# A hybrid encoder block on eight cores: another order of the front's middle

**Profile.** How to read it: one execution, slowest core, us unless ns; L and a number is a source line. 1 busy time by engine, 2 the same in 40 slices (tenths; PEclk the granted TensorE clock), 3 DMA queues, 4 the chain that set the end, 5 groups by cost and what they waited for, 6 DMA issues and landing times.

```text
span 1189.0 us, 17479 instructions; the slowest of 8 cores (1180.3 to 1189.0 us)
## 1 busy us (share of the span) xinstructions
PE 1111.4 (93%) x5308; PEld 480.4 (40%) x5308; DVE 582.2 (49%) x723; ACT 537.9 (45%) x709; POOL 177.2 (15%) x331
## 2 busy tenths in 40 slices
PE   1498899899999999999989999999999999999996
PEld 0243344333443333444434444444444434444442
DVE  5617864698856555535454343111744543433113
ACT  1546475899999999322641111113222621111112
POOL 1115410000110000321111111111111111111101
PEclk9999999999999999999999999999999989999998
DMA  9984130001433221997435455455993445545523
GB/s 170 179 210 89 27 61 9 10 18 18 66 49 66 36 36 27 149 190 131 72 56 86 72 75 76 67 76 94 203 214 66 72 71 80 79 72 73 72 35 141
DMA packets 69317, 100.98 MB, mean 85 GB/s; under 512 B 20976, under 2 KB 28656, under 8 KB 69232
## 3 DMA queue, kind: packets, MB, share of 16 engines
q0 software_dynamic: 41024, 68.99, 37.9%
q1 hardware_dynamic: 27776, 30.10, 9.6%
q10 hardware_dynamic: 432, 0.79, 0.2%
HBM read 153.21 MB, written 8.39 MB: 136 GB/s over the span
## 4 chain that ended last, share of the span: by engine, by line
PE 86%; ACT 5%; issue 2%; DVE 2%; DMA 2%; SPq 1%; POOLq 0%; ACTq 0%; POOL 0%; DVEq 0%
PE psb L1043 24%; PE psb L817 20%; PE psb L1056 13%; PE psb L945 9%; PE psb L963 8%; PE psb L880 5%; PE psb L924 3%; DMA U<-x_t 2%; ACT U L1152 2%; PE psb L974 1%; ACT xha L1152 1%; PE psb L850 1%; PE psb L991 1%; DVE hT L1287 1%; PE psb L822 1%
## 5 line engine op out<-in xcount | busy, mean ns | idle before, releaser
L1152 ACT ACTIVATE U<-psb 128x1024 bf16<-128x1024 f32 x171 | 169.6, 1021 | 10.2 <-PE psb L945 9.3
L945 PE MATMUL psb<-U,KV 128*128 128x512 bf16 x512 | 151.6, 377 | 8.0 <-ACT xha L1152 4.0
L1088 ACT ACTIVATE tt<-psb 128x512 f32<-128x512 f32 x93 | 55.3, 597 | 212.6 <-PE psb L1043 119.5
L1403 DVE RECIPROCAL tt<-psb 64x512 f32<-64x512 f32 x32 | 107.4, 3355 | 76.9 <-PE psb L963 76.5
L1043 PE MATMUL psb<-U,KV 128*128 128x512 bf16 x640 | 141.8, 383 | 0.0
L1425 DVE SCALAR_TENSOR_TENSOR U<-psb,small,U 128x512 f32<-128x512 f32 x64 | 48.0, 750 | 152.3 <-PE psb L1056 125.8
L963 PE MATMUL psb<-U,KV 128*128 128x512 bf16 x342 | 101.5, 378 | 0.4 <-ACT U L1152 0.4
L1043 PE MATMUL psb<-U,wr 128*128 128x512 bf16 x432 | 96.4, 384 | 2.9 <-DVE tt L1445 2.9
L1043 PEld LDWEIGHTS psb<-U,KV 128*128 128x128 bf16 x640 | 63.4, 99 | 77.9 <-issue 4.2
L1152 ACT ACTIVATE xha<-psb 128x1024 bf16<-128x1024 f32 x85 | 86.7, 1020 | 4.0 <-PE psb L945 3.8
L1088 ACT ACTIVATE wq<-psb 128x512 f32<-128x512 f32 x50 | 29.8, 597 | 116.3 <-PE psb L1043 77.3
(11 more groups left out here) (191 smaller groups left out, 1467.4 us busy)
## 6 DMA issues: line engine op xcount, KB each, us to landing
KV<-w_gu_c POOLq DMA_DIRECT2D x44, 256.0 KB, 4.6
U<-x_t SPq DMA_DIRECT2D x32, 256.0 KB, 5.8
wr<-w_ada_c POOLq DMA_DIRECT2D x32, 256.0 KB, 5.8
U<-x_t SPq DMA_DIRECT2D x16, 512.0 KB, 17.1
out<-U SPq DMA_DIRECT2D x29, 256.0 KB, 3.7
wr<-w_gu_c POOLq DMA_DIRECT2D x28, 256.0 KB, 4.7
KV<-w_ada_c POOLq DMA_DIRECT2D x4, 1024.0 KB, 30.7
KV<-w_gate_c POOLq DMA_DIRECT2D x16, 256.0 KB, 6.8
```

The costliest lines, as they stand in the source:

```text
L945: m = e.matmul(bank(2 * (N % 2) + i), kT[:, hd, kt * 128:(kt + 1) * 128], qT[:, hd, :], start=True, stop=True)
L1088: e.activation(out=tiles[i], in_=bank(T.bank[label][0]), func=AF.Tanh, scale=0.5).then_inc(s[sem], 1)
L1152: e.activation(out=pT[N % NPT], in_=PSB[N % 2][:, :], func=AF.Exp, scale=ATTN_SCALE).then_inc(s["exp"], 1)
L1403: e.reciprocal(out=rec[o, :], in_=b[dn, lo:lo + 512]).then_inc(s["rc"], 1)
```

**Starting point.**

| what | value |
|---|---|
| time, median of three runs | 1191.01 us (1189.46 to 1259.74) |
| the profiled execution: its own time | 1190.58 us |
| its span | 1189.0 us on the slowest core (1180.3 to 1189.0 over eight) |
| granted TensorE clock, mean of each core | 0.989 to 0.995 |
| TensorE busy | 1111.4 us, 93% of the span |
| VectorE busy | 582.2 us, 49% |
| ScalarE busy | 537.9 us, 45% |
| GpSimd busy | 177.2 us, 15% |
| chain that ended last | TensorE 86%, ScalarE 5%, VectorE 2%, transfers 2% |

**Computes.**

```python
h = rms_norm(x, g_norm_mix) * (1.0 + scale_m) + shift_m      # scale, shift from silu(c) @ w_ada + b_ada
q_a, kv_a, k_rope, conv_in, gate_logits = split(h @ w_in)     # 256 | 128 | 32 | 1024 | 2048
q = rms_norm(q_a, g_q_a) @ w_q_up                             # 8 heads, 64 + 32 (rotary)
kv = rms_norm(kv_a, g_kv_a) @ w_kv_up                         # 8 heads, keys 64 + values 64
y_a = attention(q, kv, rope(k_rope)) @ w_attn_o
u, u_gate = split(conv_in)                                    # 512 channels each
z = silu(layer_norm(depthwise_conv31(u * sigmoid(u_gate))))
merged = sigmoid(g_a) * y_a + sigmoid(g_b) * (z @ w_conv_out)
x = x + gate_m * (merged @ w_out)
h2 = rms_norm(x, g_norm_ffn) * (1.0 + scale_f) + shift_f
x = x + gate_f * ((silu(h2 @ w_gate) * (h2 @ w_up)) @ w_down) # width 2816
return rms_norm(x, g_final)
```

**Modification.** The squares of x are written where the normed input of the same chunk comes later (`hT`), for all groups, and no ring or semaphore is kept for them. The two sines are put among the squares of group 0. The gated pairs are ordered by group rather than by weight, the pieces of the norms are spread among them, and the diagonal tiles are begun sooner. 24 small matmuls on a constant tile, whose output is overwritten, are put ahead of the first pair. The first projection waits for the normed input in two steps of four chunks, some transfers wait for another event, and the shuffles of groups 2 and 3 go group by group.

```diff
--- before.py
+++ after.py
@@ -142,7 +142,7 @@
 
     def xs(g, cs):
         for c in cs:
-            square(("xs", g, c), g != 1 or c < 4)
+            square(("xs", g, c), False)
         do("xs", g, cs)
 
     def xm(g, cs):
@@ -150,24 +150,27 @@
             if c == 0:
                 t.use(("xst", g), turn["n"] % 8)
                 turn["n"] += 1
-            event = t.full(("xst", g)) if c == 7 else t.up("sts")
-            if g != 1 or c < 4:
-                t.ends("sq", t.at[("ring", ("xs", g, c))], event)
         do("xm", g, cs)
 
     def xr(g):
         t.mark(("xr", g), "rs")
         F.append(("xr", g))
 
-    def pairs(g, cs, between=None):
-        for c in cs:
-            out(("cu", g, c))
-            if between:
-                between()
-            out(("ug", g, c))
-            n = t.ring("t", ("ug", g, c), NT)
-            t.ends("t", n, t.free(("cu", g, c)))
-            do("glu", g, (c,))
+    def products(g, c, between=None):
+        out(("cu", g, c))
+        if between:
+            between()
+        out(("ug", g, c))
+
+    def gated(g, c):
+        n = t.ring("t", ("ug", g, c), NT)
+        t.ends("t", n, t.free(("cu", g, c)))
+        do("th", g, (c,))
+        do("glu", g, (c,))
+
+    def pair(g, c, between=None):
+        products(g, c, between)
+        gated(g, c)
 
     def kva(g):
         square(("kva", g))
@@ -209,6 +212,8 @@
     for c in range(8):
         xs(0, (c,))
         xm(0, (c,))
+        if c in (3, 6):
+            F.append(("sine", c // 4))
     xr(0)
     do("xn", 0, range(8))
     t.use(("mods", 0), turn["n"] % 8)
@@ -218,74 +223,81 @@
     xs(1, range(8))
     xm(1, range(8))
     xr(1)
+    F.append(("warm",))
     do("xn", 1, range(8))
     do("h", 1, range(8))
-    for c in range(4):
-        pairs(0, (c,))
-        if c == 3:
-            xm(2, range(4))
-            xs(2, range(4, 8))
-        pairs(1, (c,))
-        if c == 2:
-            xs(2, range(4))
-    xm(2, range(4, 8))
+    pair(0, 0)
+    pair(0, 1)
+    pair(1, 0)
+    pair(1, 1)
+    pair(0, 2)
+    xs(2, range(8))
+    pair(1, 2)
+    xm(2, range(8))
     xr(2)
-    do("xn", 2, range(8))
-    for a in (0, 2):
-        b = a + 1
-        kva(a)
-        kva(b)
-        rmsk(a)
-        kr(a)
-        rmsk(b)
-        if a == 0:
-            do("h", 2, range(8))
-        kr(b)
-        if a == 0:
-            xs(3, range(4))
-            out(("qa", 0, 0))
-            xm(3, range(4))
-            xs(3, range(4, 8))
-            out(("qa", 0, 1))
-            xm(3, range(4, 8))
-            xr(3)
-            qs(0, 0)
-            qs(0, 1)
-        else:
-            qa(a, 0)
-            qa(a, 1)
-        small("kn", a, (0,))
-        qst(a)
-        small("kn", a, (1,))
-        if a == 0:
-            pairs(2, (0,))
-            do("xn", 3, range(4))
-            small("kn", 0, (2, 3))
-            small("v", 0, (0, 1))
-            do("xn", 3, range(4, 8))
-            small("v", 0, (2, 3))
-            do("h", 3, range(4))
-            qa(1, 0)
-            qa(1, 1)
-            pairs(2, (1,), lambda: qst(1))
-            do("h", 3, range(4, 8))
-            do("dg", 0, (0, 1))
-            small("kn", 1, (0, 1))
-            n = 2
-            for i, (g, c) in enumerate(((3, 0), (3, 1), (2, 2), (2, 3), (3, 2), (3, 3))):
-                pairs(g, (c,))
-                do("dg", 0, range(n, n + 2))
-                n += 2
-                if i == 1:
-                    small("kn", 1, (2, 3))
-                elif i > 2:
-                    small("v", 1, {3: (0,), 4: (1,), 5: (2, 3)}[i])
-        else:
-            qa(3, 0)
-            small("kn", 2, (2,))
-            qa(3, 1)
-            small("kn", 2, (3,))
-            small("v", 2, range(4))
+    products(0, 3)
+    do("xn", 2, range(4))
+    gated(0, 3)
+    do("xn", 2, range(4, 8))
+    pair(1, 3)
+    do("h", 2, range(8))
+    do("dg", 0, (0,))
+    kva(0)
+    kva(1)
+    rmsk(0)
+    kr(0)
+    rmsk(1)
+    kr(1)
+    do("dg", 0, (1, 2, 3))
+    qa(0, 0)
+    qa(0, 1)
+    xs(3, range(8))
+    pair(2, 0, lambda: qst(0))
+    pair(2, 1)
+    do("dg", 0, (4,))
+    xm(3, range(8))
+    xr(3)
+    small("kn", 0, (0, 1))
+    products(2, 2)
+    do("xn", 3, range(8))
+    gated(2, 2)
+    do("h", 3, range(8))
+    small("kn", 0, (2, 3))
+    small("v", 0, (0, 1))
+    pair(2, 3)
+    small("v", 0, (2, 3))
+    do("dg", 0, (5, 6))
+    qa(1, 0)
+    qa(1, 1)
+    pair(3, 0, lambda: qst(1))
+    do("dg", 0, (7, 8))
+    small("kn", 1, (0, 1))
+    pair(3, 1)
+    do("dg", 0, (9, 10))
+    small("kn", 1, (2, 3))
+    small("v", 1, (0,))
+    pair(3, 2)
+    do("dg", 0, (11, 12))
+    small("v", 1, (1, 2))
+    pair(3, 3)
+    do("dg", 0, (13,))
+    small("v", 1, (3,))
+    kva(2)
+    kva(3)
+    rmsk(2)
+    kr(2)
+    rmsk(3)
+    kr(3)
+    qa(2, 0)
+    qa(2, 1)
+    small("kn", 2, (0,))
+    qst(2)
+    small("kn", 2, (1,))
+    qa(3, 0)
+    small("kn", 2, (2,))
+    qa(3, 1)
+    small("kn", 2, (3,))
+    small("v", 2, range(4))
     for i in range(2):
         t.rings["w"][i] = t.full(("qa", NG - 1, i))
     for k in range(16):
...
@@ -656,8 +668,8 @@
 
         def sqt(label):
 
-            if label[0] == "xs" and label[1] == 1 and label[2] >= 4:
-                return zst[1][:, label[2] - 4, :]
+            if label[0] == "xs":
+                return hT[:, label[2], gcol(label[1])]
             return sq[T.tile[("sq", label)][0]]
 
         def shuffle(e, g, half, blocks, moved):
@@ -699,14 +711,13 @@
                 if g == 2:
                     e.wait_ge(s["win4"], 16)
                 else:
-                    e.wait_ge(s["wv"], 16)
+                    e.wait_ge(s["win0"], 16)
                 for c in range(8):
                     e.wait_ge(s["xh"], 8 * (g - 2) + c + 1)
                     e.dma_start(out=xs[g % 2][:, c, :], in_=x_d[c, :, gcol(g)]).then_inc(s["xl%d" % (8 * (g % 2) + c)], 16)
             for a in (0, 2):
-                for half in range(2):
-                    for g in (a, a + 1):
-                        shuffle(e, g, half, (0, 1), "zsa")
+                for i in range(4):
+                    shuffle(e, a + (i // 2 if a else i % 2), i % 2 if a else i // 2, (0, 1), "zsa")
                 keys(a)
                 keys(a + 1)
 
@@ -747,7 +758,7 @@
             e.wait_ge(s["xl10"], 16)
             for i in (1, 5, 2, 6, 3, 7, 4, 8, 0):
                 if i == 0:
-                    e.wait_ge(s["xl5"], 32)
+                    e.wait_ge(s["xl3"], 32)
                 e.dma_start(out=win9[:, i, :, :], in_=win_d[i]).then_inc(s["win%d" % i], 16)
             e.dma_start(out=wkr, in_=wkr_d).then_inc(s["wkr"], 16)
             e.dma_start(out=wkn, in_=wkn_d).then_inc(s["wkn"], 16)
@@ -758,9 +769,8 @@
             e.dma_start(out=wcv, in_=wcv_d).then_inc(s["wcv"], 16)
             e.dma_start(out=wq, in_=wq_d).then_inc(s["wq"], 16)
             for a in (0, 2):
-                for half in range(2):
-                    for g in (a, a + 1):
-                        shuffle(e, g, half, (2, 3), "zsb")
+                for i in range(4):
+                    shuffle(e, a + (i // 2 if a else i % 2), i % 2 if a else i // 2, (2, 3), "zsb")
             load(("mod", 16), wada_d[16])
             load(("mod", 17), wada_d[17])
             for j in range(18, 48):
@@ -861,8 +871,13 @@
                         begin(("xst", g))
                     b, full = T.bank[("xst", g)][0], s["fl%d" % T.bank[("xst", g)][0]]
                     need(T.at[("sq", ("xs", g, c))])
-                    e.matmul(bank(b), ones[:, :], sqt(("xs", g, c)), start=(c == 0),
-                             stop=(c == 7)).then_inc(s["sts"] if c < 7 else full, 1)
+                    m = e.matmul(bank(b), ones[:, :], sqt(("xs", g, c)), start=(c == 0), stop=(c == 7))
+                    if c == 7:
+                        m.then_inc(full, 1)
+                elif kind == "warm":
+                    b = begin(("cu", 0, 0))[0]
+                    for _ in range(24):
+                        e.matmul(bank(b)[:, 0:128], ones[:, :], ones[:, :], start=True, stop=True)
                 elif kind == "mods0":
                     b, _ = begin(("mods", 0))
                     for j in range(16):
@@ -875,8 +890,8 @@
                         e.wait_ge(s["win%d" % i], 16)
                     b, full = begin(label)
                     for k in range(8):
-                        if kind == "cu" and label[2] == 0:
-                            e.wait_ge(s["hw"], 8 * g + k + 1)
+                        if kind == "cu" and label[2] == 0 and k % 4 == 0:
+                            e.wait_ge(s["hw"], 8 * g + k + 4)
                         m = e.matmul(bank(b), win9[:, i, k, :], hT[:, k, gcol(g)], start=(k == 0), stop=(k == 7))
                     m.then_inc(full, 1)
                 elif kind == "kva":
@@ -1100,10 +1115,10 @@
                     c = label[2]
                     e.wait_ge(s["xl%d" % (8 * (g % 2) + c)], 16 * (g // 2 + 1))
```

(13 more changed lines are left out.)

**Effect.** The edit saved 1.1% of the run time.

The kernel after takes 1176.86 us (median of four runs, 1176.42 to 1178.08), beside 1190.89 us for the kernel before in the same comparison. The ratio is 0.9888, with a 95% interval of 0.9868 to 0.9907: 13.3 us of 1190.9 by the ratio, 14.0 us by the medians. That is within 2%, clear of the measurement's uncertainty, and about twice the 6.9 us that was forecast.

What follows compares the result with a forecast made beforehand. TensorE was taken to bound the stretch; of 8.3 us idle and 3.5 us of lowered clock, 11.8 us in all, about 7 us would come back, sines and small matmuls adding nothing: 1184 us, range 1177 to 1191 us.

Steps and rivals of the forecast that it cites:

- TensorE bounds the stretch where the change acts: Between 60 and 70 us TensorE is busy 10.00 of 10.00 us, with 48 matmuls of about 0.21 us each.
- Earlier sines give nothing: At the start, sooner sines advance the first norm but not the two transfers that hold TensorE; counted as nothing.
- The 24 small matmuls only move the slow start and count as zero: Ahead of the first projections: 43 matmuls took 12.34 us, not 9.0, a slow start merely moved; counted as zero.
- About 7 of the 11.8 us of waits and slow matmuls come back: Between 90 and 140 us: 8.3 us idle plus 3.5 us of lowered clock, about 7 us won by pairs between pieces.
- Those 11.8 us come from work put in short dependent pieces: Around 90 to 125 us, squares, sums, the root and the key norm were said to cause the whole 11.8 us.
- Table switches fall on ScalarE, which has room: In the middle, added table switches fall on ScalarE, busy 6.3 to 6.7 of 10 us; no loss counted.
- The feared loss: Group 0's pairs need weights about 3 us earlier, diagonal tiles join DVE's chain: gain given back, ending near 1193 us.

**Why the forecast had the way right and half the size.**

The main cause of the outcome is the order in which the three engines walk the front's middle. With that order alone put back, and all else of the change kept, the kernel took 1191.30 us, ratio 1.0007 [0.9997, 1.0017] to before: the gain of 14.0 us was gone. That the order gives the gain with nothing else of the change was not run; as written it needs the squares in a place of their own. Point by point:

- TensorE bounds the stretch where the change acts: right. From the first projection to the first convolution TensorE did the same 435 weight loads in 112.19 us before and 98.57 us after (core 0), and what was shortened there reached the end: the first convolution starts 13.5 us sooner on the mean of the cores, and the stages behind it are about as long as before (1022.8 and 1022.5 us on the slowest core of each).
- Earlier sines give nothing: right as far as the whole opening shows it. The first projection starts at 51.98 us before, at 52.38 us after, and at 51.90 us in the kernel after without its small matmuls, where core 0 waited 1.72 us for the transfer of its weights. The sines were not moved alone.
- The 24 small matmuls only move the slow start and count as zero: right. Ahead of the projections they take 2.31 us on core 0, 0.096 us each for a quarter of the columns; the projections take 0.43 us each at the slow pace and 0.22 us at the fast one, so they run mostly at the slow pace. With them the first 51 projections take 11.17 us, without them the first 12 take 4.62 us. But they delay the first projection, and what is left is too small to measure: 1177.10 us without them, 1176.86 us with them, and 1190.72 us for the kernel before with them alone (ratio 1.0007).
- About 7 of the 11.8 us of waits and slow matmuls come back: this is the step that failed, a term mis-sized. What could be won was sized about right. Between the first projection and the first convolution core 0 of before was idle for 9.6 us, as against 8.3 forecast, and the slow matmuls of the middle cost 3.4 us by the granted clock (0.97 over 112.19 us), as against 3.5. But nearly all of it came back and not six tenths. On core 0 idle time fell by 7.0 us and busy time by 6.65 us. About 2.7 us of the latter belong to the first projections (15 matmuls in 5.97 us, where 0.22 us each would make 3.3 us), which the small matmuls relieved at the price of a later start. That leaves about 7.0 + 4.0 = 11 us for the middle, where 7 were forecast. The other cores had more to give: on the mean of the eight, idle time fell from 10.5 to 2.0 us. The kernel after without the small matmuls gains 12.3 us between these two marks (111.64 and 99.35 us). The forecast's share of 7 in 11.8 had no row behind it. The two parts of the sum went together: in the kernel after TensorE waited no longer than 1.1 us at a time on core 0, and the granted clock of the whole stretch was 1.00.
- Those 11.8 us come from work put in short dependent pieces: right for the waits at the squares (0.98 and 1.92 us), and not the whole of it. The longest wait, 3.05 us, came from where an instruction stood in VectorE's order, as told below.
- Table switches fall on ScalarE, which has room: right. The table loads in the stretch are 10 instead of 6, at 1.28 us each; ScalarE's busy time rose by 4.9 us (62.55 to 67.49) and no wait of TensorE is put down to it beyond 0.5 us. The page "ScalarE: Activation LUTs" of the Trainium skill, section "What ACT_TABLE_LOAD costs", gives about 1283 ns for one load and adds about 1380 ns of drain to each switch. The trace agrees on the load and shows no such drain: in the kernel before a load starts at 121.74 us, 0.02 us behind the root, and the tanh at 123.04 us, 0.02 us behind the load.
- The feared loss (weights needed sooner, diagonal tiles in VectorE's chain, 1193 us): did not come. Behind the first projection no wait of TensorE for a transfer shows on any core in the stretch, and the longest wait for VectorE is 1.1 us.

The range, 1177 to 1191 us, has the result at its very edge: 0.14 us below it by the medians, 0.6 us inside it by the ratio (0.9888 x 1190.89 = 1177.6 us).

How the waits arise is shown by one of them. The second half of group 3's input was ready to be made, but stood in VectorE's order behind a query norm and a gated product, which waited for a root, a table load of 1.28 us and a tanh on ScalarE; TensorE waited 3.05 us. Four pairs put in the order of the groups, a one-line edit of the kernel before, filled that time and took 4.6 us off (1185.31 us, ratio 0.9961). The Trainium skill says in "TensorE: Matmul & The Clock Gate", section "Architectural detail", that ScalarE and VectorE are strict first-in, first-out queues, and the trace agrees: the input's second half ran at 124.48 us, right behind the product at 123.88 us.

But the waits do not add up one by one. Moving the sum of the squared queries as well only turned its wait of 1.92 us into one of 2.61 us for the queries' banks (106.99 us from the first projection to the first convolution, as against 106.91), and a further pair moved made it 108.19 us. Putting the norm of group 3 back between the queries and their squares cost the kernel after 2.7 us of that stretch (1179.63 us); taking it out of that place in the kernel before, while the normed input stayed behind a gated product on VectorE, made a new wait of 5.55 us and a slower kernel (1194.14 us). So of the 13.9 us by which the stretch is shorter, 4.7 are shown for the place of group 3's first pairs and 2.7 for that of its norm, each in one setting, and 1.6 are the small matmuls', which brought no time. The other 5 or so went with the order too, but which moves bring them (the norm of group 2, the split of product and gate, the diagonal tiles) wasn't tried alone, and stays open.

**What to carry to other kernels.**

Where three engines walk one list, look at each wait of the bounding engine for what stands ahead of the awaited instruction on its own engine, and ask whether it is really needed first; work that depends on a long chain should stand behind what others wait for. Then look at the next step before moving a single piece: filling a wait with bounding work was worth the wait and the slow matmuls behind it once here (4.6 us), and nothing where root, banks and copies of the next step were not in time. In sizing such a change, take idle time and slow matmuls together over the whole stretch and over all cores, and do not discount them without a row.

**What the runs showed of the hardware.**

Behind some of its waits TensorE's matmuls ran at the lower of its two levels (1.2 and 2.4 GHz). In the kernel before, core 0, the opening and then stretches right behind the waits of 1.92 and 3.05 us (length, TensorE busy and matmuls, weight loads, VectorE, ScalarE, GpSimd, granted clock, share of the transfer engines, GB/s):

```profile
54.03:60.00 5.97, 5.97 (x15) 2.14 (x16) 4.90 (x8) 5.08 (x8) 0.00 (x0) 1.00 1.07 171
105.00:107.60 2.60, 2.60 (x7) 0.91 (x6) 0.80 (x2) 2.41 (x5) 0.64 (x2) 0.50 0.44 100
125.00:128.30 3.30, 3.26 (x8) 1.15 (x9) 3.30 (x5) 0.93 (x2) 3.14 (x6) 0.52 0.20 44
```

The granted clock is 0.50 and 0.52 in the last two. The Trainium skill describes this in "TensorE: Matmul & The Clock Gate", Part 1: the clock falls to half when the engine has been idle and is released by activity; these rows agree.

Not every wait was followed by a slow stretch, and not on every core. All eight cores of the kernel before waited 1.92 us at the same sum, about 1.8 us at the next bank and about 3.05 us at group 3's input. Behind the last all eight were slow; behind the 1.8 us none was; behind the 1.92 us cores 0, 2 and 7 were, and the other five were not. Core 0 and then core 1, from 98 to 115 us:

```profile
98.00:115.00 17.00, 12.87 (x50) 5.11 (x50) 8.75 (x18) 12.48 (x22) 7.64 (x14) 0.90 0.41 85
98.00:115.00 17.00, 13.15 (x60) 5.66 (x59) 10.48 (x19) 11.89 (x20) 4.67 (x9) 1.00 0.35 74
```

So the clock's cost as read on core 0, the slowest core, is not that of every core.

What was not expected is the first row of the opening: 15 matmuls in 5.97 us, 0.40 us each, while the column says 1.00. The trace of this core has no record of the granted clock ahead of 59.9 us, and a stretch without a record counts as 1.00 in the column. There the matmuls' spacing tells the clock, 0.43 us at the lower level and 0.22 us at the higher one. That is why a sum made with the column misses some 3 us of slow matmuls in the opening.
